# Hybrid encoder layer on eight cores: the sample rows move to the front of the first stage, one product moves from GpSimd to VectorE, and attention's first loads change order

## The diff under test

The sample chunk gets the number -1 and goes first, so the pipeline begins at round -3 and ends with the drain of chunk 15, a full one. Waits on "the chunk before" now also hold for chunk 0. The product of the input gate (`ii * uc`) is issued on DVE: the half 0 ahead of the norm, half 1 behind it. In attention, the prompt's loads 0 to 23 go ahead of the new keys and of the merge stage's input, and the cached keys are loaded only once PE has finished unit 30 of attention (key blocks of 256 for one head pair).

```diff
-        SMP = 16
-        NCH = 17
+        SMP = -1
+        NCH = 16
...
-        def pool_inputs(c, h):
+        def dve_inputs(c, h):
             n = rows(c)
-            G.wait_ge(a_gate.h, a_gate.at(("i", c, h, 1)))
-            G.tensor_tensor(out=ii[h][:, :, 0:n], in0=ii[h][:, :, 0:n], in1=uc[h][:, :, 0:n], op=ALU.mult).then_inc(
-                g_ix.h, g_ix.up((c, h)))
+            V.wait_ge(a_gate.h, a_gate.at(("i", c, h, 1)))
+            V.tensor_tensor(out=ii[h][:, :, 0:n], in0=ii[h][:, :, 0:n], in1=uc[h][:, :, 0:n], op=ALU.mult).then_inc(
+                v_in.h, v_in.up(("ix", c, h)))
...
         def sync_stage1():
-            for c in range(2):
+            for c in range(-1, 1):
                 sync_x(c)
...
-            for s in range(-2, NCH):
+            for s in range(-3, NCH):
                 on(s, pool_cast, 0)
                 on(s + 1, pool_tail)
                 on(s, pool_cast, 1)
-                on(s, pool_inputs, 0)
-                on(s, pool_inputs, 1)
                 on(s, pool_gelu_gate)
                 on(s + 1, pool_gelu_argument)
...
         def dve_stage1():
-            for s in range(-2, NCH + 1):
+            for s in range(-3, NCH + 1):
                 on(s, dve_conv, 0)
                 on(s, dve_conv, 1)
                 on(s - 1, dve_scan, 1)
                 on(s - 1, dve_gated)
+                on(s, dve_inputs, 0)
                 on(s + 2, dve_norm)
+                on(s, dve_inputs, 1)
                 on(s + 1, dve_values1)
                 on(s, dve_scan, 0)
...
         def sync_keys():
             for l, (hp, c) in enumerate(loads):
+                if l == 24:
+                    sync_new_keys()
+                    sync_merge_inputs()
                 if l >= NKV:
                     Y.wait_ge(p_o.h, p_o.at(load_until[l - NKV]))
                 Y.dma_start(out=kv[l % NKV][:], in_=KV_d[hp, c]).then_inc(d_kv[l % NKV].h, d_kv[l % NKV].up(l, 16))
 
         def pool_sample_keys():
+            G.wait_ge(p_o.h, p_o.at(30))
...
         pool_new_keys()
-        sync_new_keys()
         sync_keys()
         pool_sample_keys()
         pool_merge_inputs()
-        sync_merge_inputs()
```

More of the change, by code:

```diff
@@ L269, in program @@
         a_gate = signal("a_gate")
-        g_ix = signal("g_ix")
         a_decay = signal("a_decay")
@@ L275, in program, with place_of @@
         d_state_out = signal("d_state_out")
+        def place_of(c):
+            return 2048 if c == SMP else c * 128
         def rows(c):
@@ L296, in sync_x @@
         def sync_x(c):
-            if c >= 2:
+            if c >= 1:
                 Y.wait_ge(v_xn.h, v_xn.at(c - 2))
@@ L323, in act_rstds @@
             A.wait_ge(p_ss.h, p_ss.at(c))
-            if c >= 1:
+            if c >= 0:
                 A.wait_ge(v_xn.h, v_xn.at(c - 1))
@@ L333, in dve_norm @@
             V.wait_ge(a_rb.h, a_rb.at(c))
-            if c == 0:
+            if c == SMP:
                 V.wait_ge(d_gT.h, d_gT.at(0))
@@ L343, in sync_own_norm @@
             n = rows(c)
-            Y.dma_start(out=XN_d[:, :, c * 128:(c + 1) * 128], in_=xn[c % 2][:, :, n - 128:n]).then_inc(
+            Y.dma_start(out=XN_d[:, :, place_of(c):place_of(c) + 128], in_=xn[c % 2][:, :, n - 128:n]).then_inc(
                 d_xno[c % 2].h, d_xno[c % 2].up(c, 16))
@@ L380, in pe_keys @@
         def pe_keys(c, j0):
-            if c == 0 and j0 == 0:
+            if c == SMP and j0 == 0:
                 T.wait_ge(d_w1[1].h, d_w1[1].at(7))
@@ L441, in act_keys @@
                 if j0 == 0:
-                    A.wait_ge(d_kt.h, d_kt.at(c - 1))
                     act_evacuate(("K", c), kvc[:, :, 0, 0:128], pb("K", c).rearrange("p (a t) -> p a t", a=4))
                 return
-            if j0 == 0 and c >= 1:
+            if j0 == 0:
                 A.wait_ge(d_kt.h, d_kt.at(c - 1))
@@ L467, in act_query_gate @@
         def act_query_gate(c):
-            act_evacuate(("Q", c), QT_all[:, :, c * 128:(c + 1) * 128], pb("Q", c).rearrange("p (a b) -> p a b", a=4), scale=0.125)
-            if c >= 2:
+            act_evacuate(("Q", c), QT_all[:, :, place_of(c):place_of(c) + 128], pb("Q", c).rearrange("p (a b) -> p a b", a=4), scale=0.125)
+            if c >= 1:
                 A.wait_ge(g_gel.h, g_gel.at(("gate", c - 2)))
@@ L477, in dve_values1 @@
                     V.wait_ge(a_vown.h, a_vown.at((c, t)))
-                    if t == 0:
-                        V.wait_ge(d_v.h, d_v.at(c - 1))
                     V.tensor_copy(out=kvc[s * 32:s * 32 + 32, :, 1, g * 128:(g + 1) * 128],
@@ L484, in dve_values1 @@
                     V.wait_ge(p_prj.h, p_prj.at(("V", c, t)))
-                    if t == 0 and c >= 1:
+                    if t == 0:
                         V.wait_ge(d_v.h, d_v.at(c - 1))
@@ L499, in sync_rows_out @@
         def sync_rows_out(c):
-            if c < SMP:
+            if c != SMP:
                 Y.wait_ge(v_vout.h, v_vout.at((c, 3)))
@@ L512, in sync_rows_out @@
                         Y.dma_start(out=VN_d[s, :, g], in_=kvc[s * 32:s * 32 + 32, :, 1, g * 128:(g + 1) * 128]).then_inc(
-                            d_v.h, d_v.up((c, s, g), 16))
+                            d_v.h, d_v.up(c if s + g == 2 else (c, s, g), 16))
                 Y.wait_ge(a_vown.h, a_vown.at((c, 3)))
@@ L516, in sync_rows_out @@
                     Y.dma_start(out=v_s[s * 64:(s + 1) * 64, :].rearrange("(q g) n -> q g n", g=2),
-                                in_=vof[s * 32:s * 32 + 32, :, :]).then_inc(d_vown.h, d_vown.up((c, s), 16))
+                                in_=vof[s * 32:s * 32 + 32, :, :]).then_inc(d_vown.h, d_vown.up(c if s else (c, s), 16))
                 Y.wait_ge(a_out.h, a_out.at(("kt", c)))
@@ L521, in pool_tail @@
         def pool_tail(c):
-            if c + 1 < SMP:
+            if 0 <= c and c + 1 < NCH:
                 G.wait_ge(a_out.h, a_out.at(("U", c, 3)))
@@ L542, in dve_conv @@
         def dve_conv(c, h):
-            if c >= 1:
+            if c >= 0:
                 V.wait_ge(g_ucb.h, g_ucb.at((c - 1, h)))
-                V.wait_ge(g_ix.h, g_ix.at((c - 1, h)))
+                V.wait_ge(v_in.h, v_in.at(("ix", c - 1, h)))
             V.wait_ge(a_out.h, a_out.at(("U", c, 3)))
@@ L548, in dve_conv @@
                 V.wait_ge(g_zero.h, g_zero.at("ub"))
-            elif c < SMP:
+            elif c != SMP:
                 V.wait_ge(g_tail.h, g_tail.at(c - 1))
@@ L631, in dve_scan @@
             V.wait_ge(a_decay.h, a_decay.at(("root", c, h)))
-            V.wait_ge(g_ix.h, g_ix.at((c, h)))
+            V.wait_ge(v_in.h, v_in.at(("ix", c, h)))
             V.tensor_tensor(out=rr[h][:, :, 0:n], in0=rr[h][:, :, 0:n], in1=ii[h][:, :, 0:n], op=ALU.mult).then_inc(
@@ L642, in dve_scan @@
             if c == SMP:
-                if h == 0:
-                    V.wait_ge(v_hg.h, v_hg.at(c - 1))
                 for k2 in range(2):
@@ L668, in dve_gated @@
             V.wait_ge(v_scan.h, v_scan.at(("end", c, 1)))
-            V.tensor_tensor(out=HG_all[:, :, c * 128:(c + 1) * 128], in0=hs[:, :, :],
+            V.tensor_tensor(out=HG_all[:, :, place_of(c):place_of(c) + 128], in0=hs[:, :, :],
                             in1=gy[c % 2][:].rearrange("p (a b) -> p a b", a=4), op=ALU.mult).then_inc(v_hg.h, v_hg.up(c))
+            if c == SMP:
+                V.tensor_copy(out=hout[:], in_=hs[:, :, :].rearrange("p c (s t) -> p c s t", s=2)[:, :, :, 63]).then_inc(
+                    v_scan.h, v_scan.up("hout"))
         def on(c, f, *a):
-            if 0 <= c < NCH:
+            if SMP <= c < NCH:
                 f(c, *a)
@@ L682, in sync_stage1 @@
             Y.dma_start(out=hin[:], in_=shT[:, :, :]).then_inc(d_state.h, d_state.up("h", 16))
-            for s in range(-2, NCH):
+            for s in range(-3, NCH):
                 on(s + 1, sync_keys_out)
                 on(s + 2, sync_own_norm)
-                if s + 4 >= 2:
+                if s + 4 >= 1:
                     on(s + 4, sync_x)
                 on(s + 1, sync_rows_out)
-            Y.wait_ge(a_out.h, a_out.at(("U", SMP - 1, 3)))
-            Y.dma_start(out=convT_p[:, :, :], in_=ub[(SMP - 1) % 2][:, :, 512:515]).then_inc(
+            Y.wait_ge(a_out.h, a_out.at(("U", NCH - 1, 3)))
+            Y.dma_start(out=convT_p[:, :, :], in_=ub[(NCH - 1) % 2][:, :, 512:515]).then_inc(
                 d_state_out.h, d_state_out.up("cp", 16))
@@ L693, in sync_stage1 @@
             Y.dma_start(out=convT_s[:, :, :, :], in_=ubs[:, :, :, 64:67]).then_inc(d_state_out.h, d_state_out.up("cs", 16))
-            Y.wait_ge(v_scan.h, v_scan.at(("end", SMP - 1, 1)))
+            Y.wait_ge(v_scan.h, v_scan.at(("end", NCH - 1, 1)))
             Y.dma_start(out=hT_p[:, :], in_=hcar[:]).then_inc(d_state_out.h, d_state_out.up("hp", 16))
@@ L748, in dve_stage1 @@
                 on(s - 1, dve_gated)
+                on(s, dve_inputs, 0)
                 on(s + 2, dve_norm)
+                on(s, dve_inputs, 1)
                 on(s + 1, dve_values1)
```

(6 more changed lines are left out.)

## The computation

```python
def hybrid_layer(x, k_past, v_past, conv_past, h_past, ...):
    xn = rms_norm(x, g_pre_mix)
    q, k, v, u, g_rnn, g_a, g_b = jnp.split(xn @ w_in, list(SPLITS), axis=-1)
    o = stick_breaking_attention(q, k_all, v_all, past_len)
    y_a = o @ w_a_out
    uc, conv_new = causal_conv(u, conv_past, w_conv, b_conv)      # width 4
    hseq, h_last = rg_lru(uc, h_past, w_r, b_r, w_i, b_i, lam)
    y_b = (hseq * jax.nn.gelu(g_rnn)) @ w_b_out
    mix = (sigmoid(g_a) * y_a + sigmoid(g_b) * y_b) @ w_o
    x = x + rms_norm(mix, g_post_mix)
    hf = square(relu(rms_norm(x, g_pre_ffn) @ w_up))
    return x + rms_norm(hf @ w_down, g_post_ffn), k, v, conv_new, h_last

def rg_lru(x, h0, ...):
    r = sigmoid(x @ w_r + b_r); i = sigmoid(x @ w_i + b_i)        # block diagonal
    log_a = -8.0 * softplus(-lam) * r
    a = exp(log_a)
    u = sqrt(-expm1(2.0 * log_a)) * (i * x)                       # i * x: "the input gate's product"
    h = scan(h_t = a_t * h_{t-1} + u_t)
```

## Where the time went without the edit

| | |
|---|---|
| time, median of 3 runs | 2717.16 us (2670.15 to 2741.02) |
| the profiled execution's own time | 2670.44 us |
| its span, slowest core (core 7) | 2669.1 us |
| mean granted TensorE clock of the cores | 0.922 to 0.933 |
| busy over the span | PE 77%, DVE 71%, ACT 66%, POOL 17% |
| the first projection starts on PE | 47.2 us, behind the first weights |
| last work of stage 1 | about 716 us |
| conv of chunk 1 starts on DVE | 130.4 us |
| product of 128x1024 f32 on POOL (L601), mean | 2993 ns |
| product of the same size on DVE (L633), mean | 1216 ns |

### One profiled run, no edit

One profiled execution on the slowest core, in us unless ns is written; L12 is line 12 of the kernel. 1 busy time (PEld: TensorE's weight loads), 2 busy tenths in 40 slices (PEclk: granted clock), 3 DMA queues, 4 the chain that ended last, 5 costly groups with the idle time before them and its releaser, 6 DMA issues.

```text
span 2669.1 us, 41675 instructions; the slowest of 8 cores (2657.5 to 2669.1 us)
## 1 busy us (share of the span) xinstructions
PE 2051.5 (77%) x11298; PEld 847.5 (32%) x11298; DVE 1885.4 (71%) x3100; ACT 1756.0 (66%) x2445; POOL 458.6 (17%) x432
## 2 busy tenths in 40 slices
PE   3788888887267677677776767766999699999993
PEld 1334444344122222122221212212444244444441
DVE  1499999998468888988889898896444703343456
ACT  2477877777478999999999999996223542111132
POOL 4143333433400000000000000000110023333321
PEclk8898999988678998999999999898999999999996
DMA  9423333221361111111111111121732522232126
GB/s 179 122 68 111 119 119 95 92 87 56 43 117 44 40 42 43 36 41 40 37 40 37 40 36 41 40 85 48 99 36 74 172 64 32 40 56 33 32 64 189
DMA packets 133761, 185.99 MB, mean 70 GB/s; under 512 B 56608, under 2 KB 91424, under 8 KB 131488
## 3 DMA queue, kind: packets, MB, share of 16 engines
q1 hardware_dynamic: 85936, 148.46, 18.7%
q0 software_dynamic: 47600, 34.87, 9.3%
HBM read 169.91 MB, written 48.26 MB: 82 GB/s over the span
## 4 chain that ended last, share of the span: by engine, by line
PE 38%; ACT 21%; DVE 16%; issue 16%; DMA 6%; POOL 1%; ACTq 1%; DVEq 1%; another core or an unknown queue 0%; SPq 0%; POOLq 0%
ACT sb_e L991 11%; PE big L1356 8%; PE big L1369 8%; PE big L1207 5%; DVE sb_uc L563 3%; PE big L352 3%; PE big L407 3%; ACT sb_lb L999 3%; DMA y_own<-sb_xty 3%; ACT sb_ab L1007 2%; PE big L920 2%; DVE sb_t L1022 2%; DMA sb_W<-w_in 2%; DVE sb_rr L659 1%; DVE sb_w L1037 1%
## 5 line engine op out<-in xcount | busy, mean ns | idle before, releaser
L991 ACT ACTIVATE sb_e<-big 128x1024 bf16<-128x1024 f32 (+3 forms) x650 | 618.0, 1102 | 80.3 <-PE big L925 72.3
L999 ACT ACTIVATE sb_lb<-sb_pp 128x1024 bf16<-128x1024 bf16 (+3 forms) x325 | 367.9, 1132 | 0.3 <-DVE sb_pp L1027 0.3
L1435 DVE TENSOR_TENSOR sb_facc<-sb_facc,big 128x512 f32<-128x512 f32 x238 | 162.0, 687 | 290.5 <-PE big L1369 290.2
L1007 ACT ACTIVATE sb_ab<-big 128x1024 bf16<-128x1024 f32 (+3 forms) x325 | 355.4, 1094 | 14.2 <-PE big L936 5.9
L920 PE MATMUL big<-sb_QT_all,sb_kv 64*128 64x512 bf16 (+3 forms) x1280 | 249.8, 383 | 126.7 <-ACT sb_e L991 80.3
L1393 ACT ACTIVATE sb_rl<-big 128x512 f32<-128x512 f32 (+1 forms) x160 | 85.0, 533 | 329.4 <-PE big L1356 320.1
L352 PE MATMUL big<-sb_xn,sb_W 128*128 128x512 bf16 (+1 forms) x1040 | 237.6, 386 | 19.6 <-DMA sb_W<-w_in 19.6
L975 PE MATMUL po<-sb_w,sb_kv 128*64 128x512 bf16 (+3 forms) x1280 | 188.9, 373 | 82.1 <-DVE sb_OT_all L1051 40.6
L936 PE MATMUL big<-sb_lb,sb_ntri 128*128 128x512 bf16 (+3 forms) x650 | 186.4, 371 | 83.0 <-ACT sb_lb L999 82.1
L1022 DVE TENSOR_TENSOR sb_t<-sb_fb,sb_e 128x1024 bf16<-128x1024 bf16 (+3 forms) x325 | 199.3, 613 | 37.1 <-DVE sb_e L1018 4.1
L948 PE MATMUL big<-sb_lb,sb_nutri 128*128 128x512 bf16 (+3 forms) x616 | 173.9, 367 | 66.5 <-ACT sb_ab L1007 66.3
(11 more groups left out here) (176 smaller groups left out, 3289.5 us busy)
## 6 DMA issues: line engine op xcount, KB each, us to landing
sb_kv<-KV_d SPq DMA_DIRECT2D x160, 256.0 KB, 2.7
sb_xT<-xT SPq DMA_DIRECT2D x16, 2048.0 KB, 9.7
KV_d<-sb_kvc SPq DMA_DIRECT2D x32, 512.0 KB, 6.0
X_d<-sb_x1s SPq DMA_DIRECT2D x17, 512.0 KB, 2.9
sb_xty<-X_d SPq DMA_DIRECT2D x17, 512.0 KB, 4.3
sb_xt<-xown SPq DMA_DIRECT2D x16, 512.0 KB, 4.4
y_own<-sb_xty SPq DMA_DIRECT2D x16, 512.0 KB, 5.1
sb_W<-w_in POOLq DMA_DIRECT2D x40, 128.0 KB, 23.1
```

The lines of the kernel that those rows point to most:

```text
L991: A.activation(out=dst[:, :, lo:512], in_=ZZ[:, g, :, lo:512], func=AF.Exp).then_inc(a_e.h, a_e.up((n, g)))
L999: A.activation(out=lb[n % 2][:, :, lo:512], in_=pp[n % 2][:, :, lo:512], func=AF.Ln, bias=1.0).then_inc(a_l.h, a_l.up(n))
L1007: A.activation(out=ab[n % 2][:, :, lo:512], in_=XX[:, :, lo:512], func=AF.Exp).then_inc(a_x.h, a_x.up(n))
```

## Timing with the edit

New time over old: 0.9887, so faster.

The change makes the kernel a little faster: the ratio of the times is 0.9887 with a 95% interval of 0.9863 to 0.9911, so between 0.9 and 1.4% less. Four runs of the kernel after lie between 2638.46 and 2641.00 us (median 2640.24). The profiled execution took 2640.03 us (span 2638.7 us on its slowest core, clocks 0.926 to 0.937), against 2670.44 us before. The two medians that stand with the result (2693.66 and 2640.24 us) can't be set against each other, because the one of before mixes in executions with a lowered clock on some cores; all comparisons here are of undisturbed ones.

What follows compares the result with a forecast made beforehand. The prediction took stage 1 to be bound by DVE. Its terms, 35 + 4 + 17 = 56 us off 2670, gave about 2614; it said 2618 us for a shorter gain per round, range 2588 to 2668.

Steps and rivals of the forecast that it cites:

- The reasoning behind it: Stage 1, DVE beside POOL: moving two products costs 2.4 us a round, gives back 4.7 (scans 2.2, norm 2.5).
- The gain per round: Stage 1: a round of about 37.3 us falls by about 2.3 us, over 15 rounds 35 us.
- The order of chunks: Stage 1's ends: about 25 us of projections come later, the drain ends about 29 us sooner; minus 4 us.
- Attention's start: Attention's first matmul, 26 us behind stage 1's last work: prompt keys first, cached ones later, give about 17 us back.
- later transfers have slack: Attention's loads: transfers moved to a later place have slack; no cost was put in the sum.
- TensorE was near its limit: Stage 1: PE nearly as full as DVE; if its clock drops below 0.96, rounds gain nothing, about 2650 us; within 2% 0.42.

## Afterwards

### Why the prediction named the right way and too large a gain

**The main cause of the measured gain is the input gate's product leaving GpSimd.** With this part alone the kernel took 2641.0 us in its profiled execution, as fast as the whole change (2640.0 us) and 29 us under the kernel before (2670.4 us). The reasoning behind it was right. VectorE sets the round of stage 1 (94.8 us busy in 100, before and after), and its instructions with two inputs in SBUF wait while GpSimd works: the two scans of a round took 5.16 us before and 3.12 after, the norm's eight instructions 8.50 and 6.39. That is 4.15 us back for 2.43 us of new work on VectorE; most rounds went from 37.1 to 35.2 us. When GpSimd got unrelated products of its own in the same places again, the round went back up to 37.8 us, and the VectorE instructions beside them were longer by 2.45 us. The Trainium skill says in "SBUF — State Buffer", section "Who interferes with whom", that a VectorE instruction with two SBUF inputs contends with a GpSimd instruction that reads SBUF, and that the port pair which they share is an exclusive lock. The trace agrees: the longest single norm instruction took 2846 ns where GpSimd's product took 2.94 us, and 1762 ns where GpSimd's longest work beside it was the 1.8 us product of the gelu gate; the norm's other instructions took 0.74 us.

**The gain per round was sized too high.** The prediction gave 2.3 us a round over 15 rounds, 35 us. Measured are 1.8 us on the mean of 14 steady rounds, 25.5 us (521.2 to 495.7 us from chunk 1 to chunk 15). Two thirds of the miss of 9.5 us are the smaller gain per round (2.1 us of the norm, where 2.5 were expected, and 2.0 of the scans, where 2.2 were), the rest is the fifteenth round, which the start does not have at its full length.

**The order of chunks: nearly even, as predicted, but not a gain.** The prediction had the start 25 us later and the drain 29 us shorter, minus 4 us together. With the order alone changed, the start was 25.0 us later and the drain 21.1 us shorter (means of the cores), and the time was the same (ratio 0.9982, interval 0.9944 to 1.002). The short sample chunk hides behind the weight loads instead of a full one, and in exchange is not worked off at the end; a pipeline's fill and drain only swap places.

**Attention's start was right in kind and sized too low.** Predicted were 17 us. With the loads alone changed, attention's first exponential came 23.1 us sooner after stage 1's last conv. The first keys are no longer issued behind GpSimd's clearing of buffers, nor do they share the DMA engines with the cached keys. The second counts for more: from stage 1's last product to the issue of the first key load it went from 9.8 to 3.3 us, and from this issue to the landing from 20.7 to 4.2 us.

**The step that failed is "later transfers have slack".** The prediction put the loads that the change moves to a later place at no cost. This was asserted for all of them and checked for none. They had slack in their own deadline, but not in what stood behind them: five transfers of the merge stage's input (4.5 MB), which nobody needs until attention's end, were issued ahead of the prompt's key load 24 on the same in-order queue of SyncE. GpSimd had just sent the cached keys and the merge weights, and the DMA engines were full (share 1.19 and 220 GB/s from 825 to 850 us), so SyncE took 30.6 us for the five issues, load 24 went out at 835.4 us and landed at 851.7, right behind the last of the five (850.8), and TensorE stood still for 20.3 us from 831.5. Attention lasted 1116.3 us instead of 1097.8, and 18.5 of the 22 us won at its start (23 with the loads alone) were given back. The loads alone changed gave a ratio of only 0.9965 (0.9939 to 0.9991), with a wait of 19.0 us at the same load.

The stall needs both halves. With the merge stage's input put behind all keys, load 24 still took 17.0 us to land, but it was issued at 808.5 us and came in time: the wait was gone, attention lasted 1096.2 us and the kernel took 2620.8 us. With the input left ahead of the keys and only the cached keys put off from unit 30 to unit 90, SyncE issued the five in 12.8 us, load 24 landed at 825.8 us, the wait was gone too, and the kernel took 2621.4 us. Either is some 19 us under the kernel after. The Trainium skill says in "DMA: Bandwidth & Descriptors", section "Queues, rings and completion order", that each DMA engine takes packets in turn from the queues that have work, and takes the descriptors of one ring in order. The traces agree with it: the same five transfers took 46.0 us from the first issue to the last landing beside the other queue's load and 19.7 us without it, and load 24, next in the same queue, landed 0.9 and 0.7 us behind them.

**The sum.** Predicted: 35 + 4 + 17 = 56 us. Measured on the cores' mean: 25.6 us in the steady rounds, nothing net at the two ends of stage 1 (23.2 us later at the start, 23.2 us shorter at the drain), 22.1 us at attention's start, minus 18.5 us for the stall and 1.6 us in the rest, which makes 27.6 (27.7 by the rounded table). Of the 28 us that are missing, the stall is two thirds and the rounds one third; the 4 us of the two ends and the 1.6 us of the rest are made up for by 5 us more at attention's start. The single parts (mean spans 30.8 us and 7.1 us shorter, 2.4 us longer) add up to 35.5 us, where the whole change has 27.6; this gap of 8 us lies in small amounts over the start of stage 1, the start of attention, attention itself and the last stages, and its cause stays open. That TensorE was near its limit, the prediction's strongest argument for no change, did not matter: it was busy 87.08 us of 100 at a clock of 0.97, and the rounds shortened all the same.

### What to carry to other kernels

- Before moving work onto the engine that limits a stage, look at what the neighbour's instruction costs that engine while it runs: here the limiting engine got 4.15 us back for taking 2.43 us of work over. Compare the same instruction with and without the neighbour beside it in the timeline.
- When a load is moved, ask not only when its data is needed but what stands behind it in its queue, and which other queue is full at that moment. A bulk load with a late deadline belongs behind the small loads with early ones.
- Moving the short piece of a pipeline from the end to the start exchanges drain for fill; work out both before counting a gain.

### What the runs showed that I had not expected

- Issuing a DMA costs SyncE 0.3 to 0.7 us in a quiet stretch here, but five issues took 12.8 us when their queue alone was busy and 30.6 us when another queue filled the engines as well. The issuing engine is held up itself, and with it all that it would issue next.
- An earlier issue alone would not have saved load 24: it landed within 1 us of the last of the five transfers ahead of it in its queue, in the kernel after (851.7 us) and with the cached keys later (825.8 us).
- Two GpSimd products of about 3 us each took 4.15 us of a round's VectorE time; eight short ones, 8.4 us of GpSimd time with the gaps between them, took 2.45 us. Their length is the likely reason, but they also read one buffer twice and not two, and no run separates the two.
